# Output tiles of an attention layer in split fp32r instead of fp32, with the wide gates moved behind them

### What does this kernel compute?

```python
q, k, v, gate = jnp.split(xn @ w_in, 4, axis=-1)          # w_in 2048 x 8192
z = einsum(q, k) * scale
a = where(strict, exp(log_sigmoid(z) + between), 0)        # between: sums of log_sigmoid(-z) of later keys
o = einsum(a, v)
y = (o * silu(gate)) @ w_out                               # then x = x + y
```

### Which lines change?

- The value weights become wide pieces: 16 pieces of 1 MB, of which each half (8 heads) is split into `wh` and `wl`.
- `u` is scaled into one fp32 tile and then split in halves of its own, high and low, which lie side by side for each head.
- For each head, `output_tiles` multiplies the high weights by both halves of u (144 columns) and the low weights by the high half (72 columns). The low products are summed in other PSUM columns than the high ones, 3 heads to a bank, and `o_move` and `o_add` add the two at the end. The 16th head takes three products of 72 columns. These PSUM banks leave no room for a gate, so
- both wide gate blocks (now those of heads 8 to 15) are computed behind the value stage, between the last `output_tiles` and the output projection.
- `weighted_x` cuts its 16 heads into chunks of 7, 7 and 2 instead of 6, 5 and 5; the last block's products share the bank of the third chunk.
- There is a third last slot; value slots come free when both their halves are split.

```diff
-CHUNKS for u = ((0, 6), (6, 11), (11, 16))
+U_CHUNKS = ((0, 7), (7, 14), (14, 16))
+O_HEADS = 3
-LAST_SLOTS = 2
+LAST_SLOTS = 3
...
+W_V = W_Q + GROUPS
+W_GATE = W_V + KT // PIECES
...
             def weighted_x(kt):
...
-                        for c, (h0, h1) in enumerate(CHUNKS):
+                        for c, (h0, h1) in enumerate(U_CHUNKS):
...
             def output_tiles(kt):
-                wait_landed(pe, ("v", kt, 0))
-                for c, (h0, h1) in enumerate(CHUNKS):
-                    if c == 0:
-                        pe.wait_ge(u_whole, kt + 1)
-                    for h in range(h0, h1):
-                        last = nc.tensor.matmul(ps[:, BANK_O + c, Q * (h - h0):Q * (h - h0 + 1)], slot(("v", kt, 0))[:, P * h:P * (h + 1)],
-                                                u[:, kt % 2, Q * h:Q * (h + 1)], ...)
-                        m0, m1 = 3 * PART_KT * h // HEADS, 3 * PART_KT * (h + 1) // HEADS
-                        if m1 > m0 and kt + 2 < HALVES * WIDE_GATES:
-                            gate_half(kt + 2, m0, m1)
+                for h in range(HEADS):
+                    half, at = divmod(h, HALF_HEADS)
+                    n = HALVES * W_V + 2 * kt + half
+                    if at == 0:
+                        pe.wait_ge(u_lo, 2 * kt + half + 1)
+                        pe.wait_ge(w_lo, n + 1)
+                    both, high = us[:, kt % 2, :, Q * h:Q * (h + 1)], us[:, kt % 2, 0, Q * h:Q * (h + 1)]
+                    wide_high, wide_low = (part[:, n % SPLITS, P * at:P * (at + 1)] for part in (wh, wl))
+                    if h == O_ALONE:
...
+                    else:
+                        c, j = divmod(h, O_HEADS)
+                        nc.tensor.matmul(o_bank(c)[:, j, :, :], wide_high, both, ...)
+                        last = nc.tensor.matmul(o_bank(c)[:, j, 1, :], wide_low, high, ...)
+                    if at == HALF_HEADS - 1:
+                        last.then_inc(w_used, 1)
...
             output_tiles(KT - 1)
+            pe.wait_ge(u_whole, KT)
+            for g in range(WIDE_GATES):
+                for i in range(HALVES):
+                    wide(W_GATE + g, i, BANKS_G[g], xqh, xql)
+                    if g > 0 and i == GATE_TRANSPOSED:
+                        gates_transposed(g - 1)
...
             for kt in range(KT):                       # VectorE
-                w_low(HALVES * W_GATE + SPLITS + kt)
                 u_scale(kt, 1)
                 add_last(kt)
+                u_low(kt, 0)
+                u_low(kt, 1)
+                if kt > 0:
+                    w_low(HALVES * W_V + 2 * (kt + 1))
+                    w_low(HALVES * W_V + 2 * (kt + 1) + 1)
+            gates, outs = HALVES * W_GATE, HALVES * W_OUT0
+            for n in range(2, 6):
+                w_low(gates + n)
+            for c in range(O_BANKS):
+                o_add(c)
+            w_low(gates + 6)
+            y_of(0)
...
+            for n in range(SPLITS):
+                w_low(outs + n)
```

More of the change, by code:

```diff
@@ L47 @@
 CHUNKS = ((0, 6), (6, 11), (11, 16))
+U_CHUNKS = ((0, 7), (7, 14), (14, 16))
+O_HEADS = 3
+O_BANKS = HEADS // O_HEADS
+O_ALONE = HEADS - 1
+HALF_HEADS = HEADS // 2
 SEEN = tuple(SPAN * (BLOCKS - t) for t in range(TB))
@@ L96 @@
 BANK_U = 0
+BANK_LAST, LAST_AT = BANK_U + 2, (U_CHUNKS[2][1] - U_CHUNKS[2][0]) * Q
 BANK_O = 3
[L98 to L101, removed]
+BANKS_G = (0, 1)
+BANK_GT = 2
+BANKS_OUT0 = (3, 4, 3, 4)
 BANKS_X1T = (5, 7, 5, 7)
@@ L113 @@
 WARM_UP = 16
-GATE_TRANSPOSED = 7
+GATE_TRANSPOSED = 2
+SCRATCH = 256
 def load_order():
@@ L123, in natives @@
         return [("n", stage, i) for i in range(GROUP)]
-    early = [what for w in range(W_Q, W_GATE) for what in wide(w)]
-    gates = [what for w in range(W_GATE, W_OUT0) for what in wide(w)]
+    early = [what for w in range(W_Q, W_V) for what in wide(w)]
+    values = [what for w in range(W_V, W_GATE) for what in wide(w)]
     for kt in range(KT):
-        early += [("k", kt, 0)] + (gates[0:2] if kt == KT - 3 else [])
-    early += [("g", i, 0) for i in range(GROUP * NATIVE_GATES)] + gates[2:4]
-    late = [what for w in range(W_OUT0, W_IN1) for what in wide(w)]
+        early += [("k", kt, 0)] + (values[0:2] if kt == KT - 3 else [])
+    early += [("g", i, 0) for i in range(GROUP * NATIVE_GATES)] + values[2:4]
+    late = [what for w in range(W_GATE, W_IN1) for what in wide(w)]
     for stage in range(STAGES * (D // WIDE)):
@@ L138, in load_order @@
     first = len(order)
[L139 to L150, removed]
+    for kt in range(4, KT):
+        if kt >= SLOTS + 2 and kt % 2 == 0:
+            order.append((late.pop(0), SLOTS + (kt - SLOTS - 2) // 2))
+        order.append((values[kt], (first + kt - 4) % SLOTS))
+    ring = [(first + KT - 4 + n) % SLOTS for n in range(SLOTS)]
+    cycle = [SLOTS + 4, ring[0], ring[1], SLOTS + 5, ring[2], ring[3], SLOTS + 6, ring[4], ring[5], SLOTS + 7] \
+        + [SLOTS + LATE_SLOTS + n for n in range(LAST_SLOTS)] + [SLOTS + n for n in range(4)]
     return order + [(what, cycle[n % len(cycle)]) for n, what in enumerate(late)]
@@ L242, in trunk @@
             gate1 = sb("gate1", [P, WIDE], F32, second)
-            sb("slots", [P, 3 * ZS - 2 * HEADS * Q - 2 * WIDE], F32, second)
+            sb("slots", [P, 2 * ZS + 5 * HQ - KT * 2 * OWN - GROUP * OWN - 2 * WIDE], F32, second)
             cs = sb("c_scaled", [P, GROUP, Q], F32, second)
             cu = sb("cu", [P, GROUP, BLOCKS, SPAN], F32, second)
-        sb("weighed", [P, 3 * ZS + HEADS * Q + D])
+        sb("weighed", [P, 2 * ZS + 5 * HQ + HEADS * Q + D])
+        gate0 = sb("gate0", [P, WIDE])
+        bg = sb("b_gated", [P, WIDE])
         ps = ctx.enter_context(nc.psum_tensor("ps", [P, 8, 512], F32))
@@ L266, in trunk @@
         a_exp, a_hi, a_lo = sem("a_exp"), sem("a_hi"), sem("a_lo")
-        u_done, u_act, u_dve, u_whole, v_done = (sem(n) for n in ("u_done", "u_act", "u_dve", "u_whole", "v_done"))
+        u_done, u_act, u_dve, u_whole = (sem(n) for n in ("u_done", "u_act", "u_dve", "u_whole"))
+        u_hi, u_lo, o_moved, o_added = (sem(n) for n in ("u_hi", "u_lo", "o_moved", "o_added"))
         ng_done, ng_read, ng_silu = sem("ng_done"), sem("ng_read"), sem("ng_silu")
@@ L471, in native_silu, with u_high, o_move @@
                 act.wait_ge(ng_read, j + 1)
-                heads = slice(GROUP * (WIDE_GATES + j), GROUP * (WIDE_GATES + j + 1))
+                heads = slice(GROUP * j, GROUP * (j + 1))
                 nc.scalar.activation(gates_t[:, heads, :], gates_t[:, heads, :], ACT.Silu).then_inc(ng_silu, 1)
             def u_scale(kt, c):
-                columns, width = columns_of(c)
+                columns, width = u_columns(c)
                 act.wait_ge(u_done, kt + 1)
-                wait(act, v_done, kt - 1)
-                nc.scalar.activation(u[:, kt % 2, columns], ps[:, BANK_U + c, 0:width], ACT.Copy,
+                wait(act, u_lo, 2 * kt)
+                nc.scalar.activation(u[:, columns], ps[:, BANK_U + c, 0:width], ACT.Copy,
                                      scale=prm[:, G_AT + kt:G_AT + kt + 1]).then_inc(u_act, 1)
+            def u_high(kt, half):
+                act.wait_ge(u_whole, kt + 1)
+                if kt > 1:
+                    act.wait_ge(w_used, HALVES * W_V + 2 * (kt - 1))
+                columns = slice(HALF_HEADS * Q * half, HALF_HEADS * Q * (half + 1))
+                nc.scalar.copy(us[:, kt % 2, 0, columns], u[:, columns]).then_inc(u_hi, 1)
+            def o_move(c):
+                wait_o(act, c)
+                nc.scalar.copy(o_sum[:, O_HEADS * c:O_HEADS * (c + 1), :], o_bank(c)[:, :, 1, :]).then_inc(o_moved, 1)
             def gate_silu(g):
@@ L485, in gate_silu, with y_high @@
                 wait(act, gate_t, g)
[L486 to L490, removed]
+                nc.scalar.activation(gate0[0:Q, :], ps[0:Q, BANKS_G[g], :], ACT.Silu, scale=rs_own[0:Q, :]).then_inc(gate_act, 1)
+            def y_high(g):
+                heads = slice(GROUP * g, GROUP * (g + 1))
+                act.wait_ge(y_ready, g + 1)
                 nc.scalar.copy(yh[:, heads, :], y_raw[:, heads, :]).then_inc(y_hi, 1)
@@ L542, in _ @@
             for kt in range(KT):
-                w_high(HALVES * W_GATE + SPLITS + kt)
+                u_scale(kt, 2)
                 u_scale(kt, 0)
-                u_scale(kt, 2)
+                u_high(kt, 0)
+                u_high(kt, 1)
+                if kt > 0:
+                    w_high(HALVES * W_V + 2 * (kt + 1))
+                    w_high(HALVES * W_V + 2 * (kt + 1) + 1)
                 if kt == 7:
-                    gate_silu(0)
                     act.dma_start(x1[0:Q, :], x_own).then_inc(own_landed, 16)
[L550 to L553, removed]
+            gates, outs = HALVES * W_GATE, HALVES * W_OUT0
+            for n in range(2, 6):
+                w_high(gates + n)
+            for c in range(O_BANKS):
+                o_move(c)
+            w_high(gates + 6)
+            w_high(gates + 7)
```

(112 more changed lines are left out.)

87 lines of the change are left out of this document (40 added, 47 removed).

### What did one profiled run look like?

The page is one execution under the profiler, slowest core; times in us unless marked ns, Lnnn a source line. Parts: engine busy times, 40 slices in busy tenths (PEclk is TensorE's granted clock), DMA queues, the critical chain, the costliest instruction groups (busy, mean ns, idle before and its releaser), DMA issues.

```text
span 646.3 us, 10144 instructions; the slowest of 8 cores (644.0 to 646.3 us)
## 1 busy us (share of the span) xinstructions
PE 623.2 (96%) x4370; PEld 552.1 (85%) x4370; DVE 341.1 (53%) x447; ACT 294.3 (46%) x354; POOL 1.2 (0%) x9
## 2 busy tenths in 40 slices
PE   6999999999999999999999999999999999999786
PEld 5555999999999999998999965689999999998543
DVE  3787433356464242222222379973664654554997
ACT  4664335545348242212222277753444444245574
POOL 0000000000000000000000000000000000000000
PEclk9899999999999999999999999999999999999699
DMA  8999999776439851779979599999999999999993
GB/s 239 328 339 332 325 304 322 199 193 199 131 87 308 280 174 55 230 239 288 304 237 304 179 318 332 332 337 340 336 323 330 339 339 340 329 332 344 336 334 117
DMA packets 30735, 178.65 MB, mean 276 GB/s; under 512 B 3228, under 2 KB 7452, under 8 KB 10268
## 3 DMA queue, kind: packets, MB, share of 16 engines
q1 hardware_dynamic: 30320, 177.29, 85.8%
q10 hardware_dynamic: 372, 0.73, 0.4%
HBM read 177.48 MB, written 0.52 MB: 275 GB/s over the span
## 4 chain that ended last, share of the span: by engine, by line
PE 67%; DMA 21%; DVE 7%; ACT 3%; SPq 1%; issue 1%; ACTq 0%; DVEq 0%
PE ps L977 12%; DMA late_ring<-w_wide 11%; DMA ring<-w_wide 10%; PE ps L1083 10%; PE ps L1188 10%; PE ps L1145 9%; PE ps L1064 9%; PE ps L1164 8%; PE ps L1002 5%; DVE w_low L303 4%; PE ps L1111 2%; PE ps L1099 1%; ACT w_high L402 1%; SPq L361 1%; PE ps L1014 0%
## 5 line engine op out<-in xcount | busy, mean ns | idle before, releaser
L303 DVE TENSOR_TENSOR w_low<-ring,w_high 128x1024 fp32r<-128x1024 f32 x94 | 112.4, 1220 | 80.1 <-ACT w_high L402 80.0
L402 ACT CAST w_high<-ring 128x1024 fp32r<-128x1024 f32 x94 | 95.1, 1046 | 88.5 <-PE ps L977 38.9
L303 DVE TENSOR_TENSOR w_low<-late_ring,w_high 128x1024 fp32r<-128x1024 f32 x66 | 78.5, 1220 | 49.2 <-ACT w_high L402 49.0
L402 ACT CAST w_high<-late_ring 128x1024 fp32r<-128x1024 f32 x66 | 66.9, 1047 | 64.8 <-PE ps L1002 29.0
L1083 PE MATMUL ps<-qp,x_halves 128*128 128x288 f32 (+2 forms) x528 | 78.3, 298 | 0.0
L1164 PEld LDWEIGHTS ps<-u,ring 128*128 128x128 f32 x512 | 68.7, 191 | 3.0
L1083 PEld LDWEIGHTS ps<-qp,x_halves 128*128 128x128 f32 x528 | 69.1, 191 | 0.1
L1164 PE MATMUL ps<-u,ring 128*128 128x72 f32 x512 | 66.9, 267 | 0.0
L1145 PE MATMUL ps<-a,x_split 128*128 128x180 f32 (+5 forms) x432 | 63.3, 303 | 0.0
L673 DVE SCALAR_TENSOR_TENSOR qp<-ps,prm,qp 128x360 fp32r<-128x360 f32 (+1 forms) x48 | 29.6, 617 | 63.8 <-ACT qp L429 63.7
L1064 PE MATMUL ps<-q_scaled,ring 128*128 128x72 f32 x512 | 62.9, 271 | 0.1
(11 more groups left out here) (139 smaller groups left out, 721.9 us busy)
## 6 DMA issues: line engine op xcount, KB each, us to landing
ring<-w_wide SPq DMA_DIRECT2D x47, 1024.0 KB, 15.4
late_ring<-w_wide SPq DMA_DIRECT2D x33, 1024.0 KB, 22.9
ring<-w_k SPq DMA_DIRECT2D x16, 1024.0 KB, 14.9
ring<-w_v SPq DMA_DIRECT2D x16, 1024.0 KB, 13.4
late_ring<-w_n SPq DMA_DIRECT2D x15, 1024.0 KB, 24.3
ring<-w_n SPq DMA_DIRECT2D x13, 1024.0 KB, 23.3
ring<-w_g SPq DMA_DIRECT2D x8, 1024.0 KB, 10.2
last_a<-w_wide SPq DMA_DIRECT2D x6, 1024.0 KB, 27.8
```

The costliest lines, as they stand in the source:

```text
L303: return engine.tensor_tensor(wl[:, n % SPLITS, :], raw_part(w, i), wh[:, n % SPLITS, :].bitcast(F32), ALU.subtract)
L402: nc.scalar.copy(wh[:, n % SPLITS, :], raw_part(w, i)).then_inc(w_hi, 1)
```

### What were the times without the change?

| what | value |
|---|---|
| time, median of 3 | 645.43 us (644.7 to 645.82) |
| span of the profiled execution, slowest core | 646.3 us (cores 644.0 to 646.3) |
| TensorE busy | 623.2 us, 96% |
| VectorE, ScalarE busy | 341.1 us, 294.3 us |
| chain that ended last | PE 67%, DMA 21%, DVE 7%, ACT 3% |
| moved by DMA | 178.65 MB, mean 276 GB/s |
| `w_high` of half a piece on ScalarE | mean 1046 ns |
| `w_low` of half a piece on VectorE | mean 1220 ns |

### What did the forecast say?

It took TensorE in the value stage, then full DMA engines from about 370 us, to bound the kernel. TensorE's later projection and the transfers' 8 to 11 us gave 645.4 + 9 = 654.5 us, 80% between 647 and 660.

### Faster or slower?

Run time went up by 2.5%.

| kernel | time | against before |
|---|---|---|
| before | 645.62 us median | |
| changed | 661.5 us median | 1.0247, 95% interval 1.023 to 1.0264 |

Some executions ran in a slower state of the chip (here one in each row, 724.8 and 739.5 us); the medians include them, the ratios don't. The change makes the kernel 2.5% slower, 15.9 us. The profiled execution spans 658.9 us on its slowest core; before, that span was 646.3 us. These two single executions lie 12.6 us apart, less than the times; stages are compared by their starts in the two traces, totals by the times.

What follows compares the result with a forecast made beforehand.

Steps and rivals of the forecast that it cites:

- the value products save nothing: Value stage: 33 fp32r products per tile at 112 ns, about 3.7 us, 0.2 us more than 32 fp32 records in 3.52.
- narrow chunks cost more: In `weighted_x`, chunks of 7, 7 and 2 heads raise the 27 products from 3.79 us to an estimated 4.05 us.
- The end of the value stage: Value stage: each `kt` costs 8.15 us, so the stage ends near 357 us.
- The gates behind the value stage: After the value stage: 16 halves at 1.28 to 1.40 us, 21 us, plus 3 to 5 us as VectorE has no slack.
- the transfers set the end: From about 370 us on: full DMA engines set the end; 8 gate pieces more, 25 us, started 14 us sooner, make 8 to 11 us.
- its own sum on TensorE, 11 us: Before the output projection: longer value stage and moved gates make it start near 382 us instead of 371.
- The rival, 641 us through value slots freed earlier: Value stage: slots free at the split let transfers fill DMA holes, winning some 14 us of queue time; about 641 us; faster 0.11.

### Why was the prediction wrong?

**The main cause.** The change makes TensorE reach the output projection later: at 387.0 us on the slowest core of the trace instead of 370.8, which is 16.2 us, and the time grew by 15.9. It saves no time in the value products. One follows the other at the pace of the weight loads, 110 to 111 ns, whether fp32 or fp32r and whether 72 or 144 columns follow; 33 products stand for 32 records. For that it pays three times:

- The wide gates, moved behind the value stage with their loads and splits and nothing else changed, cost 5.5 us (ratio 1.0085, interval 1.0068 to 1.0101): they no longer fill the 1.1 us hole after the first `weighted_x` (the products that form u), nor ride on the output tiles, where half a gate piece came some 0.2 us cheaper, 14 times. Together that is some 4 us, and the rest was not traced. TensorE did not wait for the splits of the gates there, 23.60 us busy of 23.60.
- The chunks of 7, 7 and 2 heads in `weighted_x` cost 4.9 us by themselves (1.0076, interval 1.0061 to 1.0092): with the columns the same, the 27 products of a tile rise from 3.79 to 4.05 us.
- Both together gave 656.2 us, where the kernel before took 645.0 on that chip: 11.2 us of the 15.9. The rest, some 5 us, belongs to the split products and the split work beside them. The traces divide it: the changed kernel enters the projection 6.2 us after the kernel with only these two edits, slowest core against slowest core. Of this, 2.2 us lie at the start of the value stage, 1.8 us in the later value tiles (8.19 us each instead of 8.07), 2.2 us in the gates (24.5 us instead of 22.3). With the value products back in fp32 and all the splits kept, the ratio fell from 1.0247 only to 1.0223, with overlapping intervals, so most of the rest goes with the split work and not with the products. Which of the splits costs what was not tried.

The Trainium skill, "TensorE: Matmul & The Clock Gate", section "LDWEIGHTS (loading the stationary operand)", gives the time of a weight load in ns as its columns divided by 1.2. That is 107 ns for 128 columns; by that rule the trace agrees, with 110 to 111 ns from load to load. The record of a single load shows 192 ns, as neighbouring ones overlap. That the load sets the pace is argued from this spacing; no run made the loads smaller.

**That the value products save nothing: right.** The prediction priced them at 112 ns from six products of the sums of log terms in the trace of before, 3.7 us for 33 of them. Measured: 3.6. With the products put back in fp32 and the rest of the change kept, the kernel still took 1.0223 times the time of before, and one tile of the value stage 8.07 us instead of 8.19.

**That narrow chunks cost more: right, and a little too small.** Estimated 4.05 us in place of 3.79; the changed kernel has 4.14. With the chunks changed alone the kernel had 4.05, with the gates moved besides 4.11.

**The end of the value stage: 357 us predicted, 362.5 measured on the slowest core. This term failed.** The prediction multiplied 16 tiles by 8.15 us from 226.8 us on. The tiles themselves cost 8.19 us, which is 0.6 us in all. The other 5 us lie at the start, which the prediction didn't look at. In the kernel before, half a gate piece stood ahead of and behind the first `weighted_x`. Without it TensorE waits 0.55 us for `a` and 1.6 us for the first scaled u. The first `weighted_x` starts at 227.90 us, 1.1 us later than the sum had it (226.5 to 227.9 over the cores). On the slowest core the clock then fell to 0.50, 1.2 GHz, and the second `weighted_x` took 5.91 us instead of 4.3. Windows of the changed kernel, 235 to 238 us, on cores 2 and 4 (PE, PEld, DVE, ACT, POOL, clock, DMA share, GB/s):

```profile
235.00:238.00 3.00, 3.00 (x14) 3.00 (x13) 1.35 (x2) 0.46 (x1) 0.00 (x0) 0.50 0.00 0
...
235.00:238.00 3.00, 3.00 (x20) 2.76 (x19) 0.54 (x1) 0.00 (x0) 0.00 (x0) 1.00 0.00 0
```

Two of the eight cores fell so (core 3 shows 0.62 in this window and the same 5.91 us), the other six stayed at 1.00. Two of those six, cores 0 and 5, lost as much later: behind the wait in the gates their clock fell, and 18 products took 5.93 and 5.96 us instead of 4.49. The four cores with a fall span 657.9 to 658.9 us, the four without 656.1 to 657.2. So the falls made the span of the slowest core 1.7 us longer in this execution, but the one shown was not alone: without it core 5 would still have ended at 658.7. With gates and chunks alone no core fell from 235 to 238 us.

**The gates behind the value stage, 24 to 26 us: right in the sum, not in its parts.** Measured 24.5, from 362.5 to 387.0. The prediction took 21 us for the 16 halves, at 1.28 to 1.40 us each, and 3 to 5 us of waits. Their products by themselves take 1.39 us a half, 22.2 us, and with gates and chunks alone the stage took 22.3 us without a wait; no row shows a half at 1.28. So the products cost 1.2 us more than reckoned and the waits, 2.2 us, less than the least expected; that the two made up for each other was luck. The waits are for VectorE, as expected. Its timeline in the changed kernel:

```profile
365.08 2.55 DVE L311 TENSOR_TENSOR w_low<-late_ring,w_high 128x1024 fp32r<-128x1024 f32 x2 [0.25 <-ACT w_high L421]
367.55 1.53 DVE L796 TENSOR_TENSOR o_sum<-ps,o_sum 128x216 f32<-128x216 f32 x5
369.00 0.22 DVE L798 COPY o_sum<-ps 128x72 f32<-128x72 f32 x1
```

Adding the high and low sums of o takes VectorE 1.7 us in which it splits nothing. Behind it ScalarE waits twice for VectorE's `y_raw`, 1.35 and 1.51 us, before it rounds the next weights. TensorE runs out of split weights and waits 1.85 us until 375.46. That these sums cause the wait is read from the order of the trace; no run left them out.

**That the transfers set the end, and so bound the loss to 8 to 11 us: wrong.** The prediction saw DMA engines full from 370 us on and took this for the limit of the rest, in both kernels. It used this to bring its own sum on TensorE, 11 us, down to 9. This step failed too. In the changed kernel, with half of layer 1's native weights not loaded (161 MB read instead of 177), the ratio was 1.0243, as with all of them. No split of its weights waits for a transfer from 440 us on. A busy share of 1.00 only told here that there was always a free slot to fill; the queue of 17 slots was ahead of TensorE. Whether the kernel before, whose splits did wait 31 us in all for two of the rings, is bound by its fetch was not tried. Its profiled execution took 52.3 us from the last projection on, the changed one 48.7, which is why the two spans lie only 12.6 us apart. Over all cores that stretch took 50.0 to 52.3 us and 48.7 to 49.3 us.

**The rival, 641 us through value slots freed earlier: it didn't happen.** The DMA line of the changed kernel has more holes in the value stage than before, not fewer (190 GB/s from 226 to 360 us instead of 222).

So the direction was right, and so was the reason that the products save nothing and that narrow chunks and moved gates cost time on TensorE. The size was off, 9 us predicted and 15.9 measured, by two steps: some 5 us were missing at the start of the value stage, and 2 us were taken off for a limit that did not bind the changed kernel.

### What carries over to other kernels?

Count weight loads before columns or passes. Up to the 216 columns seen here a product came at the pace of its weight load, so an fp32 product of 72 columns (two records) and its split fp32r ones (two products) cost the same, and very unequal chunks cost more than even ones. Before moving work that fills gaps to a place of its own, look at each hole that it filled, the first iteration above all, and at the engine that must feed it there. Full DMA engines don't prove a fetch limit; ask whether anything waits for a landing, and leave out some bytes to see. And look at every core: the slowest one had lost 1.6 us to a fall of the clock, yet a core without that fall ended only 0.2 us sooner, as it had lost as much in another place.

### What did the runs show that was not expected?

Halving the columns of 240 value products left their spacing at 111 ns but made the kernel slower, 686.9 us where before took 650 on that chip. TensorE was busy without a break (4.00 us of 4) with products of 72 columns, then its clock fell to 0.50, 1.2 GHz, and over the whole value stage it was 0.87 to 0.89 on all eight cores. With 144 columns in those products, the changed kernel's slowest core ran at 0.99 from 226 to 360 us. The kernel before, with fp32 products of 72 columns in two records each, ran at 1.00 there. What the runs show is only that a stream of narrow fp32r products, dense by the busy share, lost the faster clock here.

On the chip of that run the clock also showed a third value. In the output projection of all four kernels that ran there it stood at 0.81 for long stretches, with only the gates moved from 406 to 420 us, while TensorE was busy 14.00 us of 14. In the traces of the kernel before and of the changed one, on their slowest cores, it was 1.00 there.

The Trainium skill, "TensorE: Matmul & The Clock Gate", Part 1, says that what passes is either 1.2 or 2.4 GHz and that activity releases the faster one. The windows with 0.50 and 1.00 agree, and 0.70 or 0.95 between them cover both. The steady 0.81 does not fit two values. And the clock fell here while TensorE was busy 4.00 us of 4, so by the busy share of the trace the sentence on activity is borne out only in part.
